# The low parts of split weights moved from GpSimd to VectorE, in TensorE's order, in a decoder layer on eight cores

**Profiler page.** How to read it: one execution, slowest core, us unless ns; L and a number is a source line. 1 busy time by engine, 2 the same in 40 slices (tenths; PEclk the granted TensorE clock), 3 DMA queues, 4 the chain that set the end, 5 groups by cost and what they waited for, 6 DMA issues and landing times.

```text
span 1476.5 us, 22484 instructions; the slowest of 8 cores (1466.6 to 1476.5 us)
## 1 busy us (share of the span) xinstructions
PE 1372.6 (93%) x9201; PEld 1318.4 (89%) x9201; DVE 768.0 (52%) x1123; ACT 591.0 (40%) x843; POOL 688.9 (47%) x310
## 2 busy tenths in 40 slices
PE   6999999999989899898999999999699997889887
PEld 6999999999989899898998888999588887889887
DVE  3232322235955829567213226766635574757775
ACT  5334332235424334243224116453444553454443
POOL 3545555573646556374343333335322123536662
PEclk9999999999999999999999999999899998789999
DMA  7544444423534435243642322231121113636662
GB/s 207 169 137 129 122 130 121 120 72 110 145 100 117 129 102 143 86 139 106 173 143 63 100 86 72 67 106 58 43 72 58 44 32 107 221 99 223 216 217 74
DMA packets 51998, 171.80 MB, mean 116 GB/s; under 512 B 7860, under 2 KB 10548, under 8 KB 51896
## 3 DMA queue, kind: packets, MB, share of 16 engines
q1 hardware_dynamic: 46528, 158.82, 35.6%
q0 software_dynamic: 2304, 8.39, 1.8%
q10 hardware_dynamic: 3064, 3.16, 1.0%
HBM read 167.92 MB, written 2.42 MB: 115 GB/s over the span
## 4 chain that ended last, share of the span: by engine, by line
PE 76%; DVE 13%; issue 5%; ACT 3%; POOL 2%; DMA 1%; SPq 0%; DVEq 0%; ACTq 0%
PE ps L441 32%; PE ps L758 9%; PE ps L454 7%; PE ps L564 6%; PE ps L456 3%; PE ps L900 3%; PE ps L1565 2%; DVE taps L983 2%; POOL wl L401 2%; PE ps L1384 1%; PE ps L1852 1%; PE ps L1556 1%; DVE eb L1693 1%; DMA raw<-in_w_tiles 1%; ACT wh L396 1%
## 5 line engine op out<-in xcount | busy, mean ns | idle before, releaser
L401 POOL TENSOR_TENSOR wl<-raw,wh 128x1024 fp32r<-128x1024 f32 x227 | 560.6, 2485 | 616.5 <-ACT wh L396 616.2
L396 ACT CAST wh<-raw 128x1024 fp32r<-128x1024 f32 x238 | 244.8, 1045 | 289.8 <-PE ps L758 115.9
L441 PE MATMUL ps<-xb,wh 128*128 128x320 f32 x1408 | 266.1, 310 | 0.0
L441 PEld LDWEIGHTS ps<-xb,wh 128*128 128x128 f32 x1408 | 220.4, 188 | 4.7 <-issue 4.0
L441 PE MATMUL ps<-xa,wh 128*128 128x388 f32 x800 | 206.8, 340 | 0.0
L441 PE MATMUL ps<-xb,wl 128*128 128x320 f32 x704 | 160.4, 309 | 0.0
L441 PEld LDWEIGHTS ps<-xa,wh 128*128 128x128 f32 x800 | 146.0, 188 | 0.0
L983 DVE SCALAR_TENSOR_TENSOR taps<-glu,wdw,taps 128x162 f32<-128x162 f32 x224 | 146.0, 722 | 0.0
L441 PE MATMUL ps<-xa,wl 128*128 128x388 f32 x400 | 136.0, 340 | 0.0
L833 DVE TENSOR_TENSOR acc_b<-acc_b,ps 128x640 f32<-128x640 f32 x80 | 65.7, 821 | 118.2 <-PE ps L758 118.2
L441 PEld LDWEIGHTS ps<-xb,wl 128*128 128x128 f32 x704 | 117.9, 188 | 0.0
(11 more groups left out here) (293 smaller groups left out, 2970.9 us busy)
## 6 DMA issues: line engine op xcount, KB each, us to landing
raw<-in_w_tiles SPq DMA_DIRECT2D x262, 512.0 KB, 3.9
raw_more<-in_w_tiles SPq DMA_DIRECT2D x32, 512.0 KB, 4.7
acc_b<-in_xb_t SPq DMA_DIRECT2D x8, 320.0 KB, 4.2
acc_a<-in_xa_t SPq DMA_DIRECT2D x8, 194.0 KB, 7.9
x_scratch<-cy ACTq DMA_DIRECT2D x1, 528.0 KB, 2.7
out_k_t<-ka ACTq DMA_DIRECT2D x1, 528.0 KB, 9.3
x1o<-x_scratch ACTq DMA_DIRECT2D x1, 528.0 KB, 6.1
out_y_t<-x1o ACTq DMA_DIRECT2D x2, 264.0 KB, 2.1
```

The source lines that it names most:

```text
L396: act.copy(high(n), raw_tile(n)).then_inc(S["w_high"], 1)
L401: eng.tensor_tensor(low(n), raw_tile(n), high(n).bitcast(F32), ALU.subtract) \
L441: mm = pe.matmul(out, w(n, kb * P, (kb + 1) * P), x[:, part, kb, cols], start=(kb == 0 and k == 0), stop=(kb == KB - 1 and k == 2))
```

**Timings so far.**

- median of 3 runs: 1480.38 us (1477.95 to 1480.58)
- profiled execution: 1478.25 us; its slowest core spans 1476.5 us, the fastest 1466.6 us
- TensorE busy: 1372.6 us (93%), 9201 matmuls
- VectorE, ScalarE, GpSimd busy: 768.0, 591.0, 688.9 us
- mean granted clock of TensorE by core: 0.951 to 0.969
- loaded from HBM: 167.92 MB, 115 GB/s over the span

**Task.**

```python
x = layer_norm(ALPHA * x + 0.5 * swiglu_half(x, p['w_ff1_up'], p['w_ff1_down']), p['ln1_g'], p['ln1_b'])
h = jnp.einsum('btd,de->bte', x, p['w_in'])
q, k, v, conv_in, gates = jnp.split(h, SPLIT_POINTS, axis=-1)
...
o_a = stick_breaking(q, k_all, v_all, q_pos, k_pos, p['b_sb']).reshape(B, T, ATT_WIDTH)
y_a = jnp.einsum('bte,ed->btd', o_a, p['w_proj_a'])
y_b, new_buf = conv_module(conv_in, conv_buf, p['w_dw'], p['b_dw'], p['ln_conv_g'], p['ln_conv_b'], p['w_proj_b'])
g_a, g_b = jnp.split(jax.nn.sigmoid(gates + p['b_gate']), 2, axis=-1)
mix = jnp.einsum('btd,de->bte', g_a * y_a + g_b * y_b, p['w_out'])
x = layer_norm(ALPHA * x + mix, p['ln2_g'], p['ln2_b'])
x = layer_norm(ALPHA * x + 0.5 * swiglu_half(x, p['w_ff2_up'], p['w_ff2_down']), p['ln3_g'], p['ln3_b'])
```

**Modification.** The low parts change their engine by a rule instead of a list: from the first key tile `kb` 0 on all are DVE's; in the conv slots POOL keeps only the two down tiles and the tile after them. DVE's low parts are placed one by one with `lows_dve`, as ACT's casts are. With it the programs of ACT and DVE in the conv slots are written anew; the taps are split 12 and 19, or 12, 8 and 11 around the additions of a down projection. The near slots hold three `pb` tiles instead of five (slots 35, 36, 43), three stay in the gap, and two come after the last far step. Two key tiles stand in the gap instead of three, so the far stage has 32 steps instead of 30, and its three tables are new. In the gap the squares and the variance are halved and interleaved. The `pa` tiles 0 and 1 are begun on six of eight blocks, and `tail_linear` uses four PSUM banks instead of two.

```diff
+TAPS_EVEN, TAPS_ODD = 12, 8
-PB_SLOT, PB_EARLY = 35, 5
+PB_SLOTS, PB_LATE = (35, 36, 43), 6
+PB_EARLY = len(PB_SLOTS)
...
-    tiles += [("pb", t) for t in range(PB_EARLY, KB)]
+    tiles += [("pb", t) for t in range(PB_EARLY, PB_LATE)]
...
+    tiles += [("pb", t) for t in range(PB_LATE, KB)]
...
-K_FIRST = 3
-LATE = (("v", 0), ("k", 3), ("k", 4), ("v", 1), ("k", 5), ("k", 6), ("k", 7), ("v", 2), ("v", 3))
+K_FIRST = 2
+LATE = (("k", 2), ("v", 0), ("k", 3), ("k", 4), ("v", 1), ("k", 5), ("k", 6), ("k", 7), ("v", 2), ("v", 3))
...
-SCORE_AT = (0, 2, 3, 5, 7, 9, 10, 12, 14, 15, 17, 18, 20, 21, 23, 24)
+SCORE_AT = (0, 2, 4, 5, 7, 9, 11, 12, 14, 15, 18, 20, 21, 23, 24, 26)
...
-LOW_BY = ["dve" if n < 3 or n >= RING_GROWS + 2 and n % 5 in (1, 3) else "pool" for n in range(W_END)]
+def low_by(n):
+
+    if n < 3 or n >= PLACE["kb", 0]:
+        return "dve"
+    if CONV_FIRST <= n < CONV_END:
+        return "pool" if STREAM[n][0] == "db" or STREAM[n - 1][0] == "db" else "dve"
+    return "pool"
...
+        def conv_odd_act(act, s):
+
+            i, j = slot_channel(s), slot_main(s)[1]
+            n, o = PLACE["ub", j, 1], 5 * i
+            highs_to(act, n + 5)
+            hib_act(act, j)
+            highs_to(act, n + 6)
+            act.wait_ge(S["own_kept"], o + 3)
+            act.mul(qt[:, i, :], own[:, (o + 2) % 3, 0:NQ], SCALE).then_inc(S["q_set"], 1)
+            for k, dst in ((3, sig_a), (4, sig_b)):
+                highs_to(act, n + 4 + k)
...
+        def conv_odd_dve(dve, s):
+
+            i = slot_channel(s)
+            j = slot_main(s)[1]
+            n = PLACE[slot_main(s)]
+            prodb_dve(dve, j)
+            lows_dve(dve, n + 5)
+            take(dve, i, 2)
+            lob_dve(dve, j)
+            lows_dve(dve, n + 6)
+            take(dve, i, 3)
+            lows_dve(dve, n + 7)
+            take(dve, i, 4)
+            lows_dve(dve, n + 8)
...
-            highs_to(act, PLACE["pb", PB_EARLY] + 2)
-            squares(0)
+            highs_to(act, PLACE["pb", PB_EARLY] + 3)
+            squares(0, range(4))
             highs_to(act, PLACE["kb", 0] + 1)
+            squares(0, range(4, KB))
+            highs_to(act, PLACE["kb", 1] + 1)
             rstd(0)
-            high_x(0, range(KB))
-            highs_to(act, PLACE["kb", 1] + 1)
-            squares(1)
-            highs_to(act, PLACE["kb", 2] + 1)
+            for kb in range(KB):
+                high_x(0, (kb,))
+                squares(1, (kb,))
+                if kb == 3:
+                    highs_to(act, PLACE["kb", 1] + 2)
             rstd(1)
...
-                for n in range(W_PA + RING + min(2 * m, m + 3), W_PA + RING + min(2 * m + 2, m + 4)):
-                    low_dve(dve, n)
+                lows_dve(dve, W_PA + RING + min(2 * m + 2, m + 4))
...
+                n = W_FF2 + KB + 3 * j - 3
+                lows_dve(dve, n + 1)
...
-                for n in range(3 * j - 4, 3 * j - 1):
-                    if n >= 0:
-                        low_dve(dve, W_FF2 + KB + n)
```

More of the change, by code:

```diff
@@ L1736, in mix_pe @@
+            for m in range(2, KB):
+                tail_linear(pe, m, W_PA + m, ax)
+            pe.wait_ge(S["mix_sum"], KB - 2)
             for kbs in (range(KB - 1), (KB - 1,)):
```

368 lines of the change are left out of this document (207 added, 161 removed).

**Predicted.** TensorE's 104 us of idleness and its time at lower clock were all there was to win; terms 34 + 13 + 9 + 12 + 14 = 82 us gave 1398 us, likeliest case 1380 to 1420, overall range 1376 to 1430.

**Outcome.** Faster: a run takes 6.1% less time than it did.

The changed kernel takes 1388.85 us (median of 4 runs, 1387.75 to 1391.05); before, on the same chip, 1480.48 us. The ratio is 0.9386, 95% interval 0.937 to 0.9402: 91.6 us less, against 82 us forecast and 1398 us predicted. The profiled execution took 1388.56 us; its slowest core, core 0, has a span of 1386.8 us and a mean granted clock of 0.99. Of the 89.7 us between the two spans, PE's busy time gives 31.4 us (1372.6 to 1341.2, the same work at a higher clock) and its idle time 58.3 us (103.9 to 45.6).

A forecast was written before the change was run, and what follows sets the result against it.

The forecast's parts named there:

- likeliest case: Whole kernel: the change works as its terms say, 1398 us, own range 1380 to 1420; chance 0.72.
- Conv slots, 34: Four conv groups: both value-projection waits go, the 20.2 us stretch becomes 11.1 us; 34 us won, lower end 24.
- because of that: Conv slots: VectorE instructions with both inputs in SBUF wait for GpSimd's low parts, so the gated pair's product comes late.
- Gap, 13: Gap: earlier casts, low parts on DVE, keys from about +12 us instead of +24.4; 13 us won, 6 to 16.
- Far, 9: Far stage: PE's 8.6 us of waits and low clock shrink, scans quicken with POOL silent; 9 us won, 2 to 13.
- Mix and moved projections, 12: Mix and near slots: two pb projections move to the far stage's end, DVE becomes the bound; 12 us won, 3 to 16.
- the 3 us of the near slots: Near slots: they lose 4 us of work to the moved pb projections, of which 3 us are counted.
- Second feed-forward, 14: Second feed-forward: rounds of 6.01 us with low parts at 1.2 us on DVE; 19 us, taken as 14; 4 to 19.
- The rule on the port: Shared GpSimd and VectorE port: moving work might not help; the 34 and the 14 would go, giving 1446 us.
- Moved, not removed: Everywhere: low parts stand in DVE's in-order queue behind reductions waiting for PE; half the sum goes, 1439 us; chance 0.10.
- Loads: Second feed-forward: loads at 229 GB/s bind it, 5 us won instead of 14, 1407 us; chance 0.13.
- Slower: Each of 16 conv slots: a low part comes late; at 6 us a slot 1494 us; chance 0.03.

The follow-up runs named there:

- e1: Changed kernel with all low parts of the conv slots back on GpSimd, new order kept on all engines: 1390.64 to 1391.57 us.
- e6: Changed kernel, low parts still on VectorE, but VectorE's old conv order put back: 1388.97 to 1389.89 us.
- e5: Changed kernel with conv low parts on GpSimd and VectorE's old conv order, ScalarE's new order kept: 1406.59 and 1408.24 us.
- e10: Changed kernel with the low parts of the gap's first two key tiles on GpSimd, the new order kept: 1386.72 us.
- e12: Changed kernel with five early pb projections in slots 35 to 39, the last three in the gap, none after the far stage: 1391.72 us.
- e4: Changed kernel with unneeded GpSimd work added in the second feed-forward, 12 subtractions, then 12 memsets: 1403.39 and 1406.68 us.
- e2: Changed kernel with three in five low parts from the second feed-forward on GpSimd's again, VectorE's at the new places: 1412.93 and 1413.06 us.
- e7: Changed kernel with the second feed-forward's low parts all on VectorE, but three together at each round's end: 1399.57 us.
- e11: Changed kernel with one more unread load of 0.524 MB per round in the second feed-forward: 1394.03 to 1396.17 us.

**Why the prediction held, and where it did not.**

The time, 1388.85 us, lies in the likeliest case's own range (1380 to 1420), 9 us below the forecast.

**What bounds the kernel.** Held: lost clock and idle time were all there was to win, and each stretch that lost its waits is at 0.99 or 1.00.

**Conv slots, 34; measured 36.1.** The size and every sign of it came (11.2 us, clock 1.00, taps at 0.31 us apiece outside POOL's tiles). The reason did not hold as it was put: "because of that", GpSimd's low parts, the product comes late. It is one of three conditions. With all low parts on GpSimd and both new orders the kernel takes 1391 us (e1), with all on DVE and the old order of DVE 1390 us (e6), and with ScalarE's new program alone 5.0 of the 7.9 us per value stretch are already gone (e5). That the 34 came out is thus no proof of the mechanism that it was given. The step I skipped was to ask what each part of the edit would do alone.

**Gap, 13; measured 12.0.** The layout (keys at +12, far start at +34; measured +12.6 and +35.3, 33.9 to 35.4 on the eight cores) held. That the low parts of the keys go to DVE did not matter: on GpSimd the two cost nothing more, and the keys start 1 us earlier (e10).

**Far, 9; measured 9.5.** Scans at 1.55 us, clock 0.99. The stage got a silent GpSimd and new tables at once, and no run parts them: how the 9.5 us are shared stays open.

**Mix and moved projections, 12; measured 11.1.** DVE is the bound, as forecast, and PE waits for it at L1842; the 3 us of the near slots are 3.1. The move as a whole is worth less than its two halves suggest: undoing it (e12) costs 4.5 us up to the down projections' end and gives back 2.5 in the mix and 1.8 in the gap, means over eight cores. Two parts of the edit in the mix stand in no sum and no run undoes them. The rings grow from the tile `pa` 0 on only in the changed kernel; in the kernel before they grow from `pa` 2 on, and DVE takes its two in five from `pa` 4 on. And six of the eight blocks of `ax` now get their high and low parts within the far stage. So the 8.0 us of the mix are not shared out.

**Second feed-forward, 14; measured 20.4.** This is the term that was mis-sized. Its working gave 19 from rounds of 6.01 us, and I took 14 without a row for the 5 us between; rounds are 6.03 us (DVE's first reductions follow each other at 1290.68 and 1296.71) and PE is busy 135.6 of 136.2 us. Low parts are at 1.22 us, where "it fits only at 1.2 us apiece". Here the mechanism is shown: POOL's reads slow DVE (e4), and without DVE as the engine the new places give nothing (e2).

**The rule on the port.** The Trainium skill (Perfetto Trace Analysis, section Optimizing Scalar/DVE Operations) says that moving work between GpSimd and VectorE might not help. Read as a forecast, it fits the conv slots and the gap, where the engine alone, with the order new, changes the median by 2 us either way (e1, e10); it does not fit the second feed-forward, where the same move is worth 20 us in the stage (e2). It gave 1446, 57 us too slow.

**The rivals.** Moved, not removed: behind the first tile no wait for a weight's low part is longer than 0.7 us in the profile after; it appears only when the low parts stand at the round's end (e7, 5.7 us of waits). Loads: no; 229 GB/s was no ceiling, as the changed kernel draws 265 in full rounds, and 331 is to be had (e11). Slower: no conv slot lost anything, PE is busy for all of their 348.5 us at clock 1.00.

**What to carry to other kernels.**

When an edit moves work to another engine and reorders it as well, price each alone before giving the gain to one of them: here ScalarE's new casts by themselves gave 5.0 of the 7.9 us of a value stretch, and either of the other two parts the rest; only the engine and then the place cured the second feed-forward; and in the gap the engine gave nothing. The slowest core is a poor witness where a wait is there on some cores and not on others: e5 looked like a return of the old waits on its slowest core, and was so in 6 of 32 places. An instruction blocked by the neighbour engine costs nothing unless something that the bottleneck engine waits for stands behind it; follow the queue, not the mean duration. Work for an engine that binds a stage goes into that engine's idle time just ahead of the stage, which the idle column of its timeline shows.
